# Layer 0 of a two-layer routed trunk: expert weights fetched as one 16 KB run per partition, with strided columns in the context's gate and up products

## The chip, the cores and the metric

The kernel runs on one core of one Trainium2 chip. The metric is device time in microseconds (us) of one execution, the median of several runs. TensorE is called PE here (its weight loads PEld), VectorE is DVE, ScalarE is ACT, GpSimd is POOL and SyncE is SP. All data is 32-bit float.

## The reference

A trunk of two layers works on 512 latent tokens and 256 context tokens of width 1024. Each layer is a token mixer and then a routed mixture of 16 experts; only layer 0 carries the context further, so layer 1 routes latent tokens alone. The change touches the mixture:

```python
def ec_moe(h, w_router, w_gate, w_up, w_down):
    B, T, D = h.shape
    cap = EC_FACTOR * T // N_EXPERTS          # 64 for the latent set, 32 for the context set
    aff = jax.nn.softmax(jnp.einsum('btd,de->bte', h, w_router, preferred_element_type=jnp.float32), axis=-1)
    gate, idx = lax.top_k(jnp.swapaxes(aff, 1, 2), cap)
    xe = jax.vmap(lambda hb, ib: hb[ib])(h, idx)
    hid = jax.nn.silu(jnp.einsum('becd,edf->becf', xe, w_gate)) * jnp.einsum('becd,edf->becf', xe, w_up)
    ye = jnp.einsum('becf,efd->becd', hid, w_down) * gate[..., None].astype(h.dtype)
    return jax.vmap(lambda ib, yb: jnp.zeros((T, D), yb.dtype).at[ib.reshape(-1)].add(yb.reshape(-1, D)))(idx, ye)
```

`h` is the normalised stream times a per-channel scale plus a shift (the modulation). Each expert has three 1024 x 1024 matrices, 12 MiB in all.

## The kernel before

Each engine has one instruction list, and semaphores order them. A layer is nine phases, each ended by a barrier of four engines (`phase_end`). Phase 6 merges the mixer's branches, phase 7 multiplies by `w_out`, phase 8 normalises, routes and picks the top tokens, and phase 9 is the loop over experts.

**Expert weights.** The six units of an expert are halves of 512 rows: gate 0 and 1, up 0 and 1, down 0 and 1, each 2 MiB in a slot of its own (`slot_ap(s)`). SP issues each unit (`expert_unit`, L2006 to L2013) as soon as PE has counted `unit_done` for the same unit of the expert before. `near_rows(l)` chooses how the 512 rows lie on the 128 partitions. In layer 1 it is true: partition p takes the four neighbouring rows 4p to 4p+3 (L2010). In layer 0 it is false: partition p takes rows p, 128+p, 256+p and 384+p (L2012):

```python
if near_rows(l):
    sp.dma_start(slot_ap(s), src.rearrange("o (p k) n -> p (o k n)", p=P)).then_inc(w_ready(s), 16)
else:
    sp.dma_start(slot_ap(s).rearrange("p (k n) -> p k n", k=4),
                 src.rearrange("o (k p) n -> p (o k) n", p=P)).then_inc(w_ready(s), 16)
```

**What must match it.** A product sums over partitions, so the other operand has to lie in the same order. The gathered tokens `xe` (96 rows in layer 0: 64 latent, 32 context; 64 rows in layer 1) are transposed by PE in eight steps (`gather_T`, L875); `rows_of(k)` hands PE either 128 neighbouring columns or, with near rows, every fourth column of a half. The hidden values `hidm` are transposed in four steps for the latent set (L935, every fourth column with near rows) and, in layer 0 only, in two steps for the context set (L942).

**One expert on PE in layer 0** (the loop at L908): gate for the latent set, gate for the context set, up for the latent set, up for the context set (`in_half`, L885), four transposes L935, eight transposes L875 for the next expert's tokens, two transposes L942, then down for both sets (`out_half`, L895). The latent set's 64 rows use two column halves of PE side by side, the context set's 32 rows four column quarters: quarter j of the context set holds columns 256j to 256j+255 of the product.

**Around PE.** DVE multiplies silu(gate) by up into `hidm` (L1728 latent, L1732 context), and at the top of its loop copies the expert's gains and target rows (L1712, L1713). In layer 0 the weighted results `ytm` are added to `moe_dram` by two accumulating scatters on POOL's queue (L1899: 128 packets of 2 KB, 128 of 1 KB); DVE's L1712 waits for the scatters of the expert before (`ig_free`). POOL also gathers the tokens two experts ahead (L1881). Layer 1 has no scatter: it places results by one-hot products on PE (L904).

**The modulation's columns.** The transposed tokens are scaled and shifted by per-partition columns. With near rows these columns must be reordered too: POOL writes `cA[1]` and `cS[1]` to `mod_dram` and reads them back permuted into `mxA`, `mxS` (L1862 to L1867, after the barrier of phase 6), and DVE waits for `mod_in` before it modulates.

Of the kernel before, what the change touches and what calls it, by code (L numbers as in the profile page):

```python
# [12 lines left out]
D, S, CTX, DEPTH = 1024, 512, 256, 2  # L13
TOK = S + CTX
P = 128
KD = D // P
# [58 lines left out]
def build(nc, A, out):  # L75
    ctx = ExitStack()
    with ctx:
# [5 lines left out]
        def sem(name):  # L83
            if name not in made:
                made[name] = ctx.enter_context(nc.semaphore(name))
            return made[name]

        def dram(name, shape):
            return nc.dram_tensor(name, shape, F32, kind="Internal").ap()
# [58 lines left out]
        ident = cst[:, CI:CI + P]  # L148
# [119 lines left out]
        hidm = cut(zone, 20992, None, 768)  # L268
# [10 lines left out]
        def bank(j):  # L279
            return PS[j // 2][:, (j % 2) * 512:(j % 2) * 512 + 512]  # L280
# [2 lines left out]
        xn_dram = [dram(f"xn_dram{l}", (TOK, D)) for l in range(DEPTH)]  # L283
        x_dram = [dram(f"x_dram{l}", (S, D)) for l in range(DEPTH)]
        moe_dram = [dram("moe_dram0", (TOK, D))]
        mod_dram = dram("mod_dram", (2, D, 2))
        g_dram = [dram(f"g_dram{l}", (D, 2)) for l in range(DEPTH)]
        u_dram = [dram(f"u_dram{l}", (64, P)) for l in range(DEPTH)]

# [82 lines left out]


        def near_rows(l):
            return l > 0

        SETS = [[(0, 0, 64, 2, 0), (1, 64, 32, 4, 512)], [(0, 0, 64, 2, 0)]]
        nslot = [96, 64]
# [32 lines left out]
        def _(pe):  # L411
            mm, tr = nc.tensor.matmul, nc.tensor.transpose
# [47 lines left out]
            for l in range(DEPTH):  # L460
                ph = NPH * l
                first = l == 0
                if first:

                    pe.wait_ge(sem("stage_in"), 80 * DEPTH)
                    for j in range(DEPTH):
                        i = tr(bank(0)[:, j * P:j * P + NP_ROWS], stage[j][0:NP_ROWS, :], ident[0:NP_ROWS, 0:NP_ROWS])
# [24 lines left out]
                for n, (src, k) in enumerate([(src, k) for src in (hi_r, lo_r) for k in range(KD)]):  # L492
                    q = k % 4
                    for _, t0, tw in both():
                        i = mm(PS[3][32 * q:32 * q + 32, t0:t0 + tw], gw[:, k, :], src[:, k, t0:t0 + tw].bitcast(F32),
                               start=(n < 4), stop=(n >= 12), skip_group_check=True)
# [45 lines left out]
                for u, name in enumerate(("qk", "v")):  # L542
                    banks = (QK_BANKS, V_BANKS)[u]
                    for half in range(2):
                        w = split_unit(l, name, half)
                        for t in range(NT):
                            if u and half == 0 and t:
                                pe.wait_ge(sem("proj_out"), l * PER["proj_out"] + t)
                            for k in range(4):
                                i = rows3(bank(banks[t]), 4 * half + k, k, t, w, half == 0 and k == 0, half == 1 and k == 3)  # L550
# [328 lines left out]
                def in_half(s, gi):  # L879
                    w = slot_ap(s).rearrange("p (k n) -> p k n", k=4)  # L880
                    _, c0, M, G, _ = SETS[l][gi]
                    W = D // G
                    for k in range(4 * (s % 2), 4 * (s % 2) + 4):
                        for j in range(G):
                            i = mm(bank(((2, 4), (3, 5))[s // 2][gi])[j * M:(j + 1) * M, 0:W], xeT[:, k, c0:c0 + M],  # L885
                                   w[:, k % 4, j * W:(j + 1) * W], start=(k == 0), stop=(k == KD - 1))
                    return i

                def out_half(s, gi):
# [18 lines left out]
                with pe.Fori(0, NE) as e:  # L908
                    pe.wait_ge(sem("xeT"), l * PER["xeT"] + e + 1)
                    for s in (0, 2):  # L910
                        if s == 2:
                            pe.wait_ge(sem("ytm"), l * PER["ytm"] + e + 1)
                            pe.sem_inc(sem("pe_turn"), 1)
                            if not first:
                                pe.wait_ge(sem("oh"), e + 1)
                                pe.sem_inc(sem("pe_turn"), 1)
                        for half in range(2):
                            if not first and s == 2:
                                place(e, 2 * half)
                                place(e, 2 * half + 1)  # L920
                            pe.wait_ge(w_ready(s + half), e * 16 + 16 * (moe_base[l][s + half] + 1))
                            pe.sem_inc(sem("pe_turn"), 1)
                            i = in_half(s + half, 0)
                            if not first:
                                i.then_inc(sem("unit_done"), 1)
                        if first:
                            i.then_inc(sem(("gate_L", "up_L")[s // 2]), 1)
                            for half in range(2):
                                in_half(s + half, 1).then_inc(sem("unit_done"), 1)
                    pe.wait_ge(sem("hid"), l * PER["hid"] + e + 2)  # L930
                    if not first:
                        pe.wait_ge(sem("oh_add"), 4 * e + 6)
                        pe.sem_inc(sem("pe_turn"), 1)
                    for b in range(4):
                        i = tr(bank(6)[:, b * P:(b + 1) * P], hidm[:, b:512:4] if near_rows(l) else hidm[:, b * P:(b + 1) * P], ident)  # L935
                    i.then_inc(sem("hid_T"), 1)
                    gather_T(e, 1)
                    if first:
                        pe.wait_ge(sem("hid_c"), e + 2)
                        pe.sem_inc(sem("pe_turn"), 1)  # L940
                        for b in range(2):
                            i = tr(bank(7)[:, b * P:(b + 1) * P], hidm[:, 512 + b * P:512 + (b + 1) * P], ident)  # L942
                        i.then_inc(sem("hid_Tc"), 1)
                    pe.wait_ge(sem("hidL"), l * PER["hidL"] + e + 1)
                    pe.sem_inc(sem("pe_turn"), 1)
                    for s in (4, 5):
                        pe.wait_ge(w_ready(s), e * 16 + 16 * (moe_base[l][s] + 1))
                        pe.sem_inc(sem("pe_turn"), 1)
                        i = out_half(s, 0)
                        if not first:  # L950
                            i.then_inc(sem("unit_done"), 1)
                    if first:
                        pe.wait_ge(sem("hidC"), e + 1)
                        pe.sem_inc(sem("pe_turn"), 1)
                        for s in (4, 5):
                            out_half(s, 1).then_inc(sem("unit_done"), 1)
# [346 lines left out]
        def _(dve):  # L1303
# [34 lines left out]
            for l in range(DEPTH):  # L1338
# [233 lines left out]
                for n, gi in enumerate(POOL_ORDER):  # L1572
                    w = WINDOWS[gi]
# [114 lines left out]
                dve.wait_ge(sem("xe_T"), l * PER["xe_T"] + 1)  # L1688
                V.tensor_copy(icur[0:ns, :], gidx[0:ns, 1:2]).then_inc(sem("icur"), 1)
                if near_rows(l):  # L1690
                    dve.wait_ge(sem("mod_in"), 32)
                modulate(0)

                def placed(e, t):
# [59 lines left out]
        def _(pool):  # L1754
# [16 lines left out]
            for l in range(DEPTH):  # L1771
# [89 lines left out]
                phase_end(pool, ph + 6)  # L1861
                if near_rows(l):  # L1862
                    for i, src in enumerate((cA[1], cS[1])):
                        pool.dma_start(mod_dram[i].rearrange("(k p) s -> p k s", p=P), src).then_inc(sem("mod_out"), 16)
                    pool.wait_ge(sem("mod_out"), 32)
                    for i, dst in enumerate((mxA, mxS)):
                        pool.dma_start(dst.rearrange("p (h k) s -> p h (k s)", h=2),  # L1867
                                       mod_dram[i].rearrange("(h p k) s -> p h (k s)", h=2, p=P)).then_inc(sem("mod_in"), 16)
                phase_end(pool, ph + 7)

                pool.wait_ge(sem("n2_xn"), l * NT + nt(l))
# [37 lines left out]
        def _(sp):  # L1909
# [20 lines left out]
            for l in range(DEPTH):  # L1930
# [83 lines left out]
                for s in range(6):  # L2014
# [2 lines left out]
                    elif s == 3:  # L2017
                        sp.wait_ge(sem("phase"), 4 * (NPH * l + 7))
                    expert_unit(0, s)
                if near_rows(l):  # L2020
                    sp.wait_ge(sem("phase"), 4 * (NPH * l + 8))
                    sp.dma_start(iota, A["iota"]).then_inc(sem("iota_in"), 16)
                with sp.Fori(1, NE) as e:
# [48 lines left out]
```

## Time and profile before

| what | value |
|---|---|
| median of 3 runs | 2666.94 us (2661.57 to 2669.48) |
| the profiled execution | 2666.26 us, span 2664.1 us |
| mean granted PE clock | 0.952 |
| PE busy | 2371.4 us, 89% |
| DVE, ACT, POOL busy | 701.8, 648.8, 571.5 us |
| bytes moved by DMA | 596.07 MB, mean 224 GB/s |
| chain that ended last | PE 69%, DMA 18%, DVE 4% |
| layer 0's experts | about 905 to 1454 us |
| layer 1's experts | about 2157 to 2640 us |

The span runs from the first to the last instruction; the execution's own time is 2.2 us longer. A busy share over the whole span mixes stages with different limits, so the two expert loops are read by themselves: by the chain of waits (what released each step), by the timeline of each engine and by what the DMA queues moved in a stretch. Queue q1 carries SP's loads, queue q0 POOL's gathers, scatters and stores.

### The profile page before, as it was taken

Reading aid. Unit: us, or ns where it says so; the run is one execution under the profiler, and the core shown is the slowest. Engines: PE = TensorE matmul, PEld = TensorE weight load, DVE = VectorE, ACT = ScalarE, POOL = GpSimd, SP = SyncE. Lnnn points to the kernel's source line nnn. Section 1 sums busy time; section 2 is a strip of 40 time slices with the busy share of each in tenths; the row PEclk is TensorE's granted clock in tenths of the full one; section 3 lists DMA queues with packets and bytes.
Section 4 is the critical chain, followed back from the end, with each engine's and each line's share of the span. In section 5 each row is a group of like instructions: output and inputs, shape, how many; then the busy total and the mean of one; then the engine's idle time right before and its main releaser. Section 6 shows DMA issues by size and latency. Waiting matters only on the chain.

```text
span 2664.1 us, 38786 instructions
## 1 busy us (share of the span) xinstructions
PE 2371.4 (89%) x16134; PEld 1546.6 (58%) x16134; DVE 701.8 (26%) x1415; ACT 648.8 (24%) x1134; POOL 571.5 (21%) x314
## 2 busy tenths in 40 slices
PE   3999979999988599999997599989999869988886
PEld 2778867888876244444443377867887623333332
DVE  3261065201023411111101425045121242222223
ACT  4253144311223011111111425233323311101001
POOL 1243231324510011111111214422466000000000
PEclk7999989999999799999998799999999889999998
DMA  6182440221323599999999336342333479999996
GB/s 235 63 287 64 122 107 21 72 72 48 103 95 131 205 387 390 390 390 389 390 389 363 103 125 245 91 103 58 97 115 121 166 291 410 406 414 416 415 415 246
DMA packets 179896, 596.07 MB, mean 224 GB/s; under 512 B 16041, under 2 KB 57393, under 8 KB 167153
## 3 DMA queue, kind: packets, MB, share of 16 engines
q1 hardware_dynamic: 166448, 563.29, 56.6%
q0 software_dynamic: 10304, 25.99, 3.6%
q10 hardware_dynamic: 3040, 5.31, 0.6%
q8 instruction: 77, 1.26, 0.2%
q14 instruction: 27, 0.21, 0.0%
HBM read 576.63 MB, written 21.07 MB: 224 GB/s over the span
## 4 chain that ended last, share of the span: by engine, by line
PE 69%; DMA 18%; DVE 4%; issue 4%; ACT 3%; SPq 1%; POOL 1%; DVEq 0%; POOLq 0%; ACTq 0%
PE ps L436 18%; PE ps L885 16%; DMA ring_lo<-in_w_gate 11%; PE ps L431 10%; PE ps L895 6%; PE ps L806 6%; PE ps L827 4%; DMA zone<-in_w_up 3%; DMA ring_lo<-in_ada_w 2%; PE ps L739 1%; PE ps L756 1%; PE ps L445 1%; PE ps L904 1%; DVE zone L1577 1%; PE ps L875 1%
## 5 line engine op out<-in xcount | busy, mean ns | idle before, releaser
L436 PE MATMUL ps<-hi_r,ring_r 128*128 128x512 f32 (+1 forms) x1792 | 474.7, 353 | 3.8 <-DVEq L353 2.0
L885 PE MATMUL ps<-ring_lo,zone 128*32 128x256 f32 (+1 forms) x3072 | 438.3, 492 | 31.8 <-DMA ring_lo<-in_w_gate 27.6
L436 PEld LDWEIGHTS ps<-hi_r,ring_r 128*128 128x128 f32 x1792 | 316.8, 190 | 52.3 <-ACTq L353 3.8
L885 PEld LDWEIGHTS ps<-ring_lo,zone 128*32 128x32 f32 (+1 forms) x3072 | 156.7, 124 | 307.5 <-issue 280.0
L1767 POOL TENSOR_TENSOR ring_r<-ring_lo,ring_r 128x2048 fp32r<-128x2048 f32 (+1 forms) x58 | 241.3, 4167 | 355.5 <-ACT ring_r L978 322.4
L436 PE MATMUL ps<-lo_r,ring_r 128*128 128x512 f32 (+1 forms) x896 | 315.4, 352 | 0.0
L895 PE MATMUL ps<-zone 128*64 128x512 f32 (+1 forms) x2048 | 287.6, 491 | 0.8
L431 PE MATMUL ps<-ring_r,hi_r 128*128 128x512 f32 x736 | 231.5, 396 | 0.0
L1881 POOL DMA_INDIRECT zone<-xn_dram,zone x36 | 40.5, 1125 | 853.3 <-DVE zone L1737 766.4
L895 PEld LDWEIGHTS ps<-zone 128*64 128x64 f32 (+1 forms) x2048 | 110.2, 124 | 161.4 <-issue 141.1
L436 PEld LDWEIGHTS ps<-lo_r,ring_r 128*128 128x128 f32 x896 | 169.9, 190 | 23.2
L431 PEld LDWEIGHTS ps<-ring_r,hi_r 128*128 128x128 f32 x736 | 136.4, 189 | 28.3 <-issue 0.8
L1603 DVE TENSOR_TENSOR zone<-zone,ps 128x768 f32<-128x768 f32 (+1 forms) x48 | 39.4, 821 | 428.7 <-ACT zone L1220 428.7
L885 PE MATMUL ps<-zone 128*32 128x256 f32 (+1 forms) x1024 | 146.8, 487 | 1.6 <-DMA zone<-in_w_up 1.6
L431 PE MATMUL ps<-ring_r,lo_r 128*128 128x512 f32 x368 | 144.3, 392 | 0.0
L1697 DVE TENSOR_TENSOR zone<-zone,ps 128x512 f32<-128x512 f32 x136 | 84.3, 682 | 199.8 <-PE ps L904 199.7
L806 PE MATMUL ps<-low_r,ring_r 128*128 128x512 f32 (+1 forms) x480 | 125.7, 354 | 0.0
L978 ACT ACTIVATE ring_r<-ring_lo 128x2048 fp32r<-128x2048 f32 x48 | 91.6, 1913 | 119.2 <-DMA ring_lo<-in_w_in 118.0
L885 PEld LDWEIGHTS ps<-zone 128*32 128x32 f32 (+1 forms) x1024 | 52.4, 123 | 89.0 <-issue 78.0
L1275 ACT ACTIVATE zone<-ps 128x512 f32<-128x512 f32 x32 | 19.1, 598 | 348.1 <-PE ps L935 348.1
L806 PE MATMUL ps<-upper_r,ring_r 128*128 128x512 f32 (+1 forms) x384 | 102.8, 354 | 0.0
L1220 ACT ACTIVATE zone<-ps 128x768 f32<-128x768 f32 (+1 forms) x48 | 33.7, 703 | 279.9 <-PE ps L806 279.8
(290 smaller groups left out, 2790.5 us busy)
## 6 DMA issues: line engine op xcount, KB each, us to landing
ring_lo<-in_w_gate SPq DMA_DIRECT2D x64, 2048.0 KB, 22.6
zone<-in_w_down SPq DMA_DIRECT2D x64, 2048.0 KB, 21.6
ring_lo<-in_w_up SPq DMA_DIRECT2D x32, 2048.0 KB
zone<-in_w_up SPq DMA_DIRECT2D x32, 2048.0 KB
ring_lo<-in_w_in SPq DMA_DIRECT2D x52, 1024.0 KB, 5.4
ring_lo<-in_ada_w SPq DMA_DIRECT2D x24, 2048.0 KB, 11.1
ring_lo<-in_w_branch SPq DMA_DIRECT2D x24, 512.0 KB, 6.4
zone<-v_dram SPq DMA_DIRECT2D x128, 64.0 KB, 2.0
```

The source lines that it names most:

```text
L431: i = mm(dst, a[:, k, t * P:(t + 1) * P], b[:, kk, :], start=start and n == 0, stop=stop and n == 2)
L436: i = mm(dst[:, t0:t0 + tw], b[:, kk, f * P:(f + 1) * P], a[:, k, t0:t0 + tw], start=start and n == 0, stop=stop and n == 2)
L806: i = mm(pb[:, t0:t0 + tw], w[:, k, (f % 2) * P:(f % 2 + 1) * P], b[:, k, t0:t0 + tw], start=(k == 0 and x == 0), stop=(k == KB - 1 and x ...
L827: i = mm(PS[2 + t % 2][:, j * 512:(j + 1) * 512], a[:, k, t * P:(t + 1) * P], b, start=(k == 0 and x == 0), stop=(k == KD - 1 and x == 2))
L885: i = mm(bank(((2, 4), (3, 5))[s // 2][gi])[j * M:(j + 1) * M, 0:W], xeT[:, k, c0:c0 + M], w[:, k % 4, j * W:(j + 1) * W], start=(k == 0), ...
L895: i = mm(bank((3, 5)[gi])[j * M:(j + 1) * M, 0:W], hidL[:, k % 4, k // 4, :] if gi == 0 else hidC[:, k % 2, k // 2, :], w[:, k % 4, j * W: ...
L978: A_(unit_hi(slot, ring_r), unit_lo(slot), ACT.Copy).then_inc(sem("w_hi"), 1)
L1220: A_(sg[f % 2][:, 0:TW(l)], PS[(f % 2) * 2 + 1][:, 0:TW(l)], ACT.Sigmoid).then_inc(sem("mg_sg"), 1)
L1603: V.tensor_tensor(dst[:, 0:TW(l)], sg[f % 2][:, 0:TW(l)], PS[(f % 2) * 2][:, 0:TW(l)], ALU.mult).then_inc(sem("mg_free"), 1)
L1697: i = V.tensor_tensor(xn[:, t, 512 * j:512 * j + 512], xn[:, t, 512 * j:512 * j + 512], bank(HOT_BANKS[t % 2][j]), ALU.add)
L1767: i = G.tensor_tensor(unit_lo(slot, ring_r)[:, x * w:x * w + w], unit_lo(slot)[:, x * w:x * w + w], unit_hi(slot, ring_r)[:, x * w:x * w + ...
L1881: G.indirect_dma_start(xe[0:ns, :], None, xn_dram[l][0:TW(l), :], bass.IndirectOffsetOnAxis(ap=icur[0:ns, 0:1], axis=0)).then_inc(sem("xe_ ...
```

## The change

`near_rows` becomes true for both layers, so layer 0's units too are loaded with four neighbouring rows (16 KB in one piece) to a partition. In layer 0 the token transposes then take every fourth column (L875), the latent hidden transposes every fourth column (L935), and the modulation's columns go through `mod_dram`, which now exists once per layer. The context set is handled with its four quarters: for gate and up, quarter j reads, of half j // 2 of the weight row, two neighbouring columns out of every four, beginning at the first or the third (j % 2); the two context transposes of `hidm` take every second column, which gives them the same row order as the down unit.

```diff
         def near_rows(l):
-            return l > 0
+            return True
...
                     for k in range(4 * (s % 2), 4 * (s % 2) + 4):
                         for j in range(G):
+                            cols = w[:, k % 4, j * W:(j + 1) * W]
+                            if gi:
+                                cols = w[:, k % 4, 512 * (j // 2):512 * (j // 2) + 512].rearrange("p (x y) -> p x y", y=4)[:, :, 2 * (j % 2):2 * (j % 2) + 2]
                             i = mm(bank(((2, 4), (3, 5))[s // 2][gi])[j * M:(j + 1) * M, 0:W], xeT[:, k, c0:c0 + M],
-                                   w[:, k % 4, j * W:(j + 1) * W], start=(k == 0), stop=(k == KD - 1))
+                                   cols, start=(k == 0), stop=(k == KD - 1))
...
                         for b in range(2):
-                            i = tr(bank(7)[:, b * P:(b + 1) * P], hidm[:, 512 + b * P:512 + (b + 1) * P], ident)
+                            i = tr(bank(7)[:, b * P:(b + 1) * P], hidm[:, 512 + b:768:2], ident)
...
                 if near_rows(l):
-                    dve.wait_ge(sem("mod_in"), 32)
+                    dve.wait_ge(sem("mod_in"), 32 * (l + 1))
...
                 if near_rows(l):
                     for i, src in enumerate((cA[1], cS[1])):
-                        pool.dma_start(mod_dram[i].rearrange("(k p) s -> p k s", p=P), src).then_inc(sem("mod_out"), 16)
-                    pool.wait_ge(sem("mod_out"), 32)
+                        pool.dma_start(mod_dram[l][i].rearrange("(k p) s -> p k s", p=P), src).then_inc(sem("mod_out"), 16)
+                    pool.wait_ge(sem("mod_out"), 32 * (l + 1))
...
-                if near_rows(l):
+                if l:
                     sp.wait_ge(sem("phase"), 4 * (NPH * l + 8))
                     sp.dma_start(iota, A["iota"]).then_inc(sem("iota_in"), 16)
```

PE, DVE and ACT keep every row in its place; the patterns of operands alone differ. POOL gains four small transfers in layer 0, between the end of the branch merge (phase 6) and the store of the normalised stream. POOL's list before, at that place:

```order
L1854 TENSOR_TENSOR zone<-zone 128x768 [waits mg_free] x2
L1859 TENSOR_TENSOR upper_r<-zone,low_r 128x2048 [waits br_hi]
L1854 TENSOR_TENSOR zone<-zone 128x768 [waits mg_free] x2
L1872 DMA xn_dram<-zone 128x6x1024 [waits phase,n2_xn]
L1881 DMA zone<-xn_dram,zone 96x1024 [waits zero_out,xn_out,phase]
```

and POOL's list now:

```order
L1857 TENSOR_TENSOR zone<-zone 128x768 [waits mg_free] x2
L1862 TENSOR_TENSOR upper_r<-zone,low_r 128x2048 [waits br_hi]
L1857 TENSOR_TENSOR zone<-zone 128x768 [waits mg_free] x2
L1867 DMA mod_dram<-small 128x8x2 [waits phase]
L1867 DMA mod_dram<-small 128x8x2
L1870 DMA small<-mod_dram 128x2x8 [waits mod_out]
L1870 DMA small<-mod_dram 128x2x8
L1875 DMA xn_dram<-zone 128x6x1024 [waits n2_xn,phase]
```

The four transfers stand ahead of the store, and the second pair waits for the first to land; line numbers below the edit are three higher than before. On SP the loads keep their order, and only their shape differs. Before, at the six first loads of layer 0's experts:

```order
L2012 DMA ring_lo<-in_w_gate 128x4x1024 [waits y] x2
L2012 DMA ring_lo<-in_w_up 128x4x1024 [waits y]
L2012 DMA zone<-in_w_up 128x4x1024 [waits phase]
L2012 DMA zone<-in_w_down 128x4x1024 x2
```

and now:

```order
L2013 DMA ring_lo<-in_w_gate 128x4096 [waits y] x2
L2013 DMA ring_lo<-in_w_up 128x4096 [waits y]
L2013 DMA zone<-in_w_up 128x4096 [waits phase]
L2013 DMA zone<-in_w_down 128x4096 x2
```

Each partition's four pieces of 1024 values have become one of 4096.

## Rows read from the trace of the kernel before

**Rows 1.** Stretches of both expert loops: busy us (instructions) by engine, PEclk, DMA share, GB/s

```profile
1320.00:1430.00 110.00, 108.22 (x977) 46.19 (x977) 12.38 (x33) 11.75 (x18) 12.15 (x9) 1.00 1.03 392
...
2300.00:2500.00 200.00, 175.85 (x804) 63.24 (x802) 49.38 (x95) 20.98 (x27) 8.08 (x6) 1.00 1.01 414
```

**Rows 2.** Chain that ended last, layer 0's experts: start us, us, what

```profile
929.24 10.68 PE ps L895 x96
...
1296.82 10.68 PE ps L895 x96
...
1355.44 7.29 PE ps L885 x80
...
1362.87 26.70 DMA zone<-in_w_up
...
1389.71 7.29 PE ps L885 x80
...
1432.76 2.28 PE ps L895 x9
```

**Rows 3.** Timeline, weight loads of the transposes, layer 0 then layer 1: start us, us

```profile
961.06 0.42 PEld L935 LDWEIGHTS ps<-cst,zone 128*128 128x128 f32 x4 [0.41 <-issue]
961.45 0.75 PEld L875 LDWEIGHTS ps<-cst,zone 96*128 96x128 f32 x8
962.14 0.23 PEld L942 LDWEIGHTS ps<-cst,zone 128*128 128x128 f32 x2
...
2233.28 0.56 PEld L935 LDWEIGHTS ps<-cst,zone 128*128 128x128 f32 x4 [1.92 <-issue]
2233.96 1.03 PEld L875 LDWEIGHTS ps<-cst,zone 64*128 64x128 f32 x8
2235.06 0.20 PEld L895 LDWEIGHTS ps<-zone 128*64 128x64 f32 x4
```

**Rows 4.** Source line L875, layer 0 then layer 1: ns of one, min/median/max

```profile
L875 PEld LDWEIGHTS ps<-cst,zone x112: 137/141/143, 961.5 to 1397.9; 96*128 96x128 f32 x112
...
L875 PEld LDWEIGHTS ps<-cst,zone x120: 192/215/217, 2206.2 to 2631.2; 64*128 64x128 f32 x120
```

**Rows 5.** Timeline of PE, layer 0: one half of the context set's up product

```profile
957.47 1.93 PE L885 MATMUL ps<-ring_lo,zone 128*32 128x256 f32 x32
```

**Rows 6.** Timelines of POOL and DVE, second expert: [idle before <-releaser]

```profile
943.78 1.55 POOL L1899 DMA_INDIRECT moe_dram<-zone  x1 [0.30 <-issue]
...
952.40 0.17 DVE L1712 COPY zone<-zone 128x2 f32 x1 [20.65 <-POOLq L1903]
...
957.59 0.69 DVE L1728 TENSOR_TENSOR zone<-zone,ps 128x512 f32<-128x512 f32 x1 [4.90 <-PE ps L885]
```

**Rows 7.** DMA queues, 947-949, 949.5-951.5, 2241-2245, 2246-2248 us: packets, MB, share of 16 engines

```profile
q0 software_dynamic: 99, 0.20, 54.5%
q1 hardware_dynamic: 97, 0.39, 51.5%
...
q0 software_dynamic: 135, 0.13, 39.4%
...
q0 software_dynamic: 68, 0.23, 21.4%
...
q1 hardware_dynamic: 53, 0.87, 102.0%
```

**Rows 8.** POOL's stores around the routing (timeline, line L1867, DMA issues, chain)

```profile
852.20 0.86 POOL L1872 DMA_DIRECT2D xn_dram<-zone  x1 [81.01 <-ACT zone L1005]
...
L1867 POOL DMA_DIRECT2D small<-mod_dram x2: 714/719/724, 2069.6 to 2070.3; - x2
...
L1864 POOL DMA_DIRECT2D mod_dram<-small x2: 893/901/909, 2057.2 to 2058.1; - x2
...
xn_dram<-zone POOLq DMA_DIRECT2D x1, 3072.0 KB, 21.5
...
896.68 4.16 DMA zone<-xn_dram,zone
```

More of the change, by code:

```diff
@@ L285, in build @@
         moe_dram = [dram("moe_dram0", (TOK, D))]
-        mod_dram = dram("mod_dram", (2, D, 2))
+        mod_dram = [dram(f"mod_dram{l}", (2, D, 2)) for l in range(DEPTH)]
         g_dram = [dram(f"g_dram{l}", (D, 2)) for l in range(DEPTH)]
@@ L1863, in _ @@
                     for i, src in enumerate((cA[1], cS[1])):
-                        pool.dma_start(mod_dram[i].rearrange("(k p) s -> p k s", p=P), src).then_inc(sem("mod_out"), 16)
-                    pool.wait_ge(sem("mod_out"), 32)
+                        pool.dma_start(mod_dram[l][i].rearrange("(k p) s -> p k s", p=P), src).then_inc(sem("mod_out"), 16)
+                    pool.wait_ge(sem("mod_out"), 32 * (l + 1))
                     for i, dst in enumerate((mxA, mxS)):
                         pool.dma_start(dst.rearrange("p (h k) s -> p h (k s)", h=2),
-                                       mod_dram[i].rearrange("(h p k) s -> p h (k s)", h=2, p=P)).then_inc(sem("mod_in"), 16)
+                                       mod_dram[l][i].rearrange("(h p k) s -> p h (k s)", h=2, p=P)).then_inc(sem("mod_in"), 16)
                 phase_end(pool, ph + 7)
```

## Prediction, written before the result

> **What bounds the kernel now.** I read the stretches first. In layer 1's expert loop the 16 DMA engines are full (share 1.01, 414 GB/s) and PE has gaps (175.85 us busy of 200). In layer 0's they are full as well (1.03, 392 GB/s), but PE hardly rests (108.22 of 110) [rows 1]. Which of the two ends last there is read from the chain: from the down product at 929.24 to the one at 1296.82 the 11 experts go by at (1296.82 - 929.24) / 11 = 33.42 us each with nothing but PE steps between. Only the last three wait for a transfer, and these take 1389.71 - 1355.44 = 34.27 us each [rows 2]. So loads need 34.27 us per expert and PE 33.42; the loads start some 10 us ahead, lose 0.85 per expert and are caught at the end. Without any transfer wait the last down product would start at 929.24 + 15 x 33.42 = 1430.5; it starts at 1432.76 [rows 2]. **2.3 us is all that faster loads can give PE in layer 0.** What the change costs PE counts 16 times.
>
> **Part 1, loads in 16 KB pieces: -2.3 us.** Layer 1's loads have this shape and move 414 GB/s against 392 [rows 1], so an expert's loads would take about 34.27 x 392 / 414 = 32.4 us, under PE's 33.42 and further under what it will be below. The waits at the end go, 2.3 us. If the loads did not get faster, the waits would still shrink, since PE becomes slower: 0 to -2.3. The loads' surplus is late nowhere else; PE is next.
>
> **Part 2, transposes: +6.4 us.** Layer 1 already has the strided ones. There the four weight loads of L935 take 0.56 us against 0.42 in layer 0, the eight of L875 1.03 against 0.75 [rows 3]: 0.42 us more for twelve. The single load is 215 ns against 141 [rows 4], so each run's last load carries some 0.07 us of tail that the next run may cover: low end 0.28. High end: from the first transpose to the step after the twelfth is 2235.06 - 2233.28 = 1.78 us in layer 1 and 962.14 - 961.06 = 1.08 in layer 0 [rows 3], 0.70 more; but in layer 1 there is a gap ahead of L875 (2233.84 to 2233.96) that layer 0 does not have, and 64 partitions instead of 96. The two context transposes (every second column) go with the dense ones, 0.23 for two [rows 3], at most 2 x 0.03 more. I take 0.40, near the sum of the rows. PE is the path and nothing covers it: 16 x 0.40 = 6.4 us (4.5 to 11.2). The eight before the loop run once; I leave them out.
>
> **Part 3, the context's gate and up products, strided: 0.** No row shows such a read. Near rows: 32 of these products take 1.93 us [rows 5], about 0.05 us each for 256 columns; as four column quarters run side by side, each has 0.2 us. With the stride it passes 16 bytes in every two columns, 128 times in 0.2 us, 1.56 ns a step. A strided weight load passes 16 bytes for every column, 128 in about 0.12 us (1.03 us for eight [rows 3]), 0.9 to 1.0 ns a step. PE has been seen to step faster than the product asks, so I take 0. The upper bound is that the halved use of what is read halves the pace: rival 2.
>
> **Part 4, the accumulating scatters beside 16 KB packets: +3 us.** DVE starts an expert with L1712, which waits for the last expert's scatters: the second is issued at 943.78 and L1712 runs at 952.40, then DVE idles 4.90 us until L1728 at 957.59 [rows 6]. L1728 ends at 958.28 and PE asks for it at 961.06 [rows 3, 6]. The slack is 4.90 + 2.78 = 7.7 us.
> While the scatter runs, the queues take turns: 99 packets of q0 beside 97 of q1 in 2 us; a scatter packet holds an engine 0.545 x 32 / 99 = 0.176 us when it is 2 KB, 0.394 x 32 / 135 = 0.093 when 1 KB (its short completion writes among them) [rows 7]. An engine has eight of each. At 32 / 99 = 0.323 us and 32 / 135 = 0.237 us a turn that is 4.5 us now. A 16 KB packet (0.87 MB / 53) holds an engine 1.02 x 32 / 53 = 0.616 us [rows 7], so a turn becomes 0.79 and 0.71 us, and the scatters take 12.0 us: 7.5 later, against 7.7 of slack. One more turn for a completion write, or a late first turn, adds 0.6 each. PE would then wait 0 to 1.0 us per expert; I take 0.2, near the lower end, where the sum itself lands: 15 x 0.2 = 3 (0 to 15).
>
> **Part 5, the tail: -1 us.** The last scatters run beside loads that are late today. If the loads are ahead, they run alone: own times 8 x (0.176 + 0.093) = 2.2 us instead of 4.5 [rows 7], so 0 to -2.3, and I take -1.
>
> **Edits at nothing.** POOL's four transfers: in layer 1 the first is issued at 2057.2 and the last at 2070.3 [rows 8], some 16 us with its landing; in layer 0 POOL idles 81.01 us before its store at 852.20 [rows 8], which covers them; uncovered they would delay the store by those 16 us. The store itself (issued 852.20, 21.5 us) is done at 873.7 and read at 896.68 [rows 8]; beside longer packets it can double before it is felt. Layer 1, DVE and ACT: no step changes.
>
> **Sum** against the profiled execution (2666.26 us; the median, 2666.94, is 0.7 above): -2.3 + 6.4 + 0 + 3 - 1 = +6. On the median: **2673 us**, +0.23%. Low ends: -2.3 + 4.5 + 0 - 2.3 = 0. High ends: 0 + 11.2 + 15 + 0 = +26. A measurement can tell about 0.3%, 8 us, from no change, so this is a forecast of no measurable change, on its slow side.
>
> **Rival 1, slower: the scatters come well after PE's request.** Gathers in layer 1 go slower beside 16 KB packets than turns of 0.79: 68 packets in 4 us, 64 / 68 = 0.94 us each [rows 7]. At that pace 16 scatter packets take 15.1 us, 10.6 later than now; PE waits 10.6 - 7.7 = 2.9 us in 15 experts, 44 us instead of part 4's 3: **2714 us**. It decides from 7.7 us of delay on; the sum stands 0.2 below. Against it: scatter packets are shorter than the gather's 4 KB ones, and a pause of q1 between two units would let several pass. The Trainium skill (DMA: Bandwidth & Descriptors, section SWDGE vs HWDGE vs iDMA) speaks against the change here: an engine changes queues only at the end of a packet, preferably no longer than 4096 bytes. By that rule the four times longer packets are themselves the fault; layer 1's trace shows 16 KB packets whose neighbours get one turn each, which bears the rule out, and the 2714 is what it gives.
>
> **Rival 2, slower: strided reads of the moving operand cost.** 128 of the context's products per expert at 0.05 us are 6.2 us; at half pace that is 6.2 x 16 = 99 us: **2772 us**, and a tenth of it already passes 8 us in all. For it: strided weight loads do cost. Against it: the step rates above. The Trainium skill (SBUF — State Buffer, section Door 1: The DMA port swizzle) says that two accesses to the same 16 bytes are needed for full pace and that each crossing into new ones costs something; by its first half the pairs are free, by its second they are not, and by both the single columns of part 2 pay, as the trace shows (215 against 141 ns). No run here shows the pairs.
>
> **Rival 3, no cost at all:** the transposes' extra time is covered as in no row of layer 1, or the scatters pass in pauses, and the loads' gain stays: -2.3 - 2.3 = -4.6, **2662 us**, or any value up to the forecast. PE is busy without a break, so a gain of over 8 us has no source that I can see.
>
> **Rival 4, the loads stay in 4 KB packets** in layer 0: parts 2 and 3 alone, and the loads are hidden by the slower PE: 2667 + 6.4 - 2.3, **2671 us**. Layer 1's packets with the same pattern speak against it.
>
> **Chances.** Forecast 0.55, its range 2667 to 2693; three in ten of it pass 8 us. Rival 1 0.15, rival 2 0.12, rival 3 0.12, rival 4 0.06. Slower by over 0.3%: 0.55 x 0.3 + 0.15 + 0.12 = 0.43. Faster by over 0.3%: a third of rival 3, 0.04. The same: 0.53. The range runs from rival 3's 2662 to rival 1's 2714 and leaves out most of rival 2 and a little at either end.
>
> **What would show it.** In layer 0: no transfer on the chain between experts; L875's loads near 1.0 us and L935's near 0.56; 0.05 us per strided product; L1712 some 7 us later in its expert, and L935 waiting for L1728 by a few tenths of a us; a cadence of 33.8 to 34.0 us. The forecast is wrong if L885 stretches (rival 2), if L935 waits for whole us (rival 1), or if the cadence stays at 33.4 (rival 3).

## The result, and the profile after

The changed kernel takes 2671.52 us (median of 17 runs, 2667.44 to 2678.51) against 2666.57 for the kernel before in the same runs (17 runs, 2660.85 to 2674.22): ratio 1.0021, 95% interval 1.0012 to 1.0030. That is 5 us slower and inside the 0.3% that the prediction called no measurable change; predicted were 2673 us, 2662 to 2714.

The profiled execution of the changed kernel took 2678.51 us, the longest of its runs, with a span of 2676.4 us, 12.3 more than before. 5.88 us of that are there before layer 0's experts begin (first expert product at 910.80, before at 904.92), and they are no cost of the change: 5.73 stand already in the branch merge (POOL's L1857 begins at 762.60, as L1854 before at 756.87), ahead of the first edit, POOL's new transfers, which add nothing; and one and the same variant, profiled twice below, began at 909.46 and at 907.12. From the first expert product to the first product after the loop (L445) it is 1469.77 - 910.80 = 558.97 us, before 1458.11 - 904.92 = 553.19: **+5.78**. This stretch, "the loop" below, is what I compare. The granted clock in it is 1.00 in both kernels until the last down product is under way (to 1437 and 1451 us) and 0.74 in both from there to L445, most of which PE spends waiting for the last scatter.

The stretches, columns as in [rows 1]: PE has no gap left in layer 0, and the rate is no higher, since PE now sets it.

```profile
1320.00:1430.00 110.00, 110.00 (x962) 45.55 (x954) 11.52 (x30) 14.08 (x21) 15.26 (x11) 1.00 1.01 392
```

The chain that ended last (start us, us, what): one expert from the middle, then the end of the loop. It answers to [rows 2].

```profile
1321.21 21.58 PE ps L888 x189
1342.79 0.68 PE ps L938 x4
1343.47 0.94 PE ps L875 x8
1344.40 0.27 PE ps L945 x2
1344.67 10.61 PE ps L898 x96
...
1461.24 4.16 DMA moe_dram<-zone
...
1469.77 3.69 PE ps L445 x64
```

No transfer stands between experts any more, not even in the last three. Every expert from the second to the last but one takes 21.58 + 0.68 + 0.94 + 0.27 + 10.61 = 34.08 us. The same five steps before, with the last scatter of the loop:

```profile
1274.09 21.22 PE ps L885 x192
1295.31 0.59 PE ps L935 x4
1295.89 0.66 PE ps L875 x8
1296.55 0.22 PE ps L942 x2
1296.77 0.05 issue
1296.82 10.68 PE ps L895 x96
...
1447.20 6.55 DMA moe_dram<-zone
```

Three things stand out. The transposes grew by 0.09 + 0.28 + 0.05 = 0.42 us, as predicted. The gate and up products grew by 0.36 us, which the prediction put at nothing. The last scatter landed 2.4 us sooner (4.16 against 6.55): while it runs, q1 starts 640 packets in the kernel before and none in the changed one, whose loads are through. Where the 0.36 lies, the timeline of PE shows: the context's products take 2.02 us for 32, against 1.93 [rows 5]; an expert has four such groups, 4 x 0.09 = 0.36.

```profile
964.23 2.02 PE L888 MATMUL ps<-ring_lo,zone 128*32 128x256 f32 x32
...
966.06 1.99 PE L888 MATMUL ps<-zone 128*32 128x256 f32 x32
```

The scatters of the first expert and what waits for them (timelines of POOL, DVE and PEld, second expert), to be read against [rows 6]:

```profile
950.35 1.55 POOL L1902 DMA_INDIRECT moe_dram<-zone  x1 [0.30 <-issue]
...
965.64 0.17 DVE L1715 COPY zone<-zone 128x2 f32 x1 [27.21 <-POOLq L1906]
...
965.87 0.69 DVE L1731 TENSOR_TENSOR zone<-zone,ps 128x512 f32<-128x512 f32 x1
...
967.98 0.56 PEld L938 LDWEIGHTS ps<-cst,zone 128*128 128x128 f32 x4 [0.43 <-issue]
```

L1715 runs 965.64 - 950.35 = 15.3 us after the second scatter's issue; before it was 952.40 - 943.78 = 8.6. That is 6.7 us later, where the prediction had worked out 7.5. DVE's 4.90 us of idle time before the multiplication are gone, but L1731 ends at 966.56 and PE asks for it at 967.98: 1.4 us are left, and PE does not wait. This is the latest scatter of the loop: for the fourteen after it L1715 runs 9.6 to 13.8 us after the issue (over all fifteen the median is 11.2; before, 8.3 to 8.6), L1731 again starts when PE's products let it, and 2.95 us are left. The queues at two moments (packets, MB, share of 16 engines; 955 to 957 us, then 958 to 960):

```profile
q1 hardware_dynamic: 41, 0.67, 86.4%
q0 software_dynamic: 44, 0.09, 24.3%
...
q1 hardware_dynamic: 42, 0.61, 72.6%
q0 software_dynamic: 156, 0.15, 46.4%
```

First the queues take turns, 44 scatter packets beside 41 weight packets, 16 x 2 / 41 = 0.78 us a turn, as worked out. Between the two q1 pauses: from 957.5 to 958.5 us it is at 14.4%, and 117 scatter packets start in that one microsecond. From 960 on q1 is nearly full again (92.5% or more in each microsecond), and q0 starts one or two packets a microsecond, the last after 965: L1715 waits for these few. The Trainium skill (DMA: Bandwidth & Descriptors, section SWDGE vs HWDGE vs iDMA) has an engine change queues only at the end of a packet; the turns agree, the damage that rival 1 drew from it did not come.

### The profile page after: what moved, and what is told of

It reads as the page before. It is cut to its first block, busy times and chain, and to the rows that moved or that the text cites. A ratio compares the mean times of both kernels' runs of the same rounds, so it can differ in the third digit from the quotient of the medians.

```text
span 2676.4 us, 38790 instructions
## 1 busy us (share of the span) xinstructions
PE 2382.4 (89%) x16134; PEld 1548.0 (58%) x16134; DVE 700.8 (26%) x1415; ACT 648.9 (24%) x1134; POOL 575.0 (21%) x318
## 4 chain that ended last, share of the span: by engine, by line
PE 72%; DMA 15%; DVE 5%; issue 4%; ACT 3%; SPq 1%; POOL 0%; DVEq 0%; POOLq 0%; ACTq 0%
PE ps L436 18%; PE ps L888 17%; DMA ring_lo<-in_w_gate 11%; PE ps L431 10%; PE ps L898 7%; PE ps L806 6%; PE ps L827 4%; DMA ring_lo<-in_ada_w 2%; PE ps L739 1%; PE ps L756 1%; PE ps L445 1%; PE ps L875 1%; PE ps L907 1%; DVE zone L1580 1%; PE ps L730 1%
## 5 line engine op out<-in xcount | busy, mean ns | idle before, releaser
L888 PE MATMUL ps<-ring_lo,zone 128*32 128x256 f32 (+1 forms) x3072 | 444.6, 498 | 33.6 <-DMA ring_lo<-in_w_gate 29.3
L888 PEld LDWEIGHTS ps<-ring_lo,zone 128*32 128x32 f32 (+1 forms) x3072 | 157.0, 123 | 314.5 <-issue 283.0
L898 PEld LDWEIGHTS ps<-zone 128*64 128x64 f32 (+1 forms) x2048 | 103.1, 124 | 165.7 <-issue 143.4
L888 PE MATMUL ps<-zone 128*32 128x256 f32 (+1 forms) x1024 | 148.0, 491 | 0.0
L888 PEld LDWEIGHTS ps<-zone 128*32 128x32 f32 (+1 forms) x1024 | 51.8, 122 | 88.7 <-issue 76.1
L1223 ACT ACTIVATE zone<-ps 128x768 f32<-128x768 f32 (+1 forms) x48 | 33.8, 703 | 280.1 <-PE ps L806 280.0
```

Of the source, the lines that this page charges most:

```text
L898: i = mm(bank((3, 5)[gi])[j * M:(j + 1) * M, 0:W], hidL[:, k % 4, k // 4, :] if gi == 0 else hidC[:, k % 2, k // 2, :], w[:, k % 4, j * W: ...
L1223: A_(sg[f % 2][:, 0:TW(l)], PS[(f % 2) * 2 + 1][:, 0:TW(l)], ACT.Sigmoid).then_inc(sem("mg_sg"), 1)
```

## The experiments

All times are medians beside the kernel before on the same chip, the ratio is to the kernel before among the same runs. "Expert" is the step from one expert's first product to the next one's, in the middle of the loop; "loop" is read as above.

| kernel | expert, us | loop, us | time, us | ratio to before (interval) |
|---|---|---|---|---|
| before | 33.41 | 553.19 | 2666.57 | |
| changed | 34.07 | 558.97 | 2671.52 | 1.0021 (1.0012 to 1.0030) |
| 1 long loads alone | 33.41 | 548.57 | 2661.34 | 0.9980 (0.9968 to 0.9992) |
| 2 strides alone | 34.07 | 558.86 | 2670.36 | 1.0007 (0.9995 to 1.0020) |
| 3 dense products | 33.71 | 553.13 | 2667.48 | 0.9996 (0.9982 to 1.0009) |
| 4 dense transposes | 33.77 to 33.82 | 554.42 | 2668.79 | 1.0003 (0.9993 to 1.0013) |
| 5 one column in four | 41.38 | 676.04 | 2785.92 | 1.046 (1.043 to 1.049) |
| 6 more on q0, 16 KB loads | 34.07 to 34.36 | 562.34 | 2672.89 | 1.0023 (1.0011 to 1.0036) |
| 7 more on q0, 4 KB loads | 34.07 | 564.83 | 2681.55 | 1.0053 (1.0037 to 1.0070) |
| 8 down in 8 KB runs | 33.71 | 552.98 | 2665.06 | 0.9993 (0.9984 to 1.0002) |
| 9 the same again | 33.71 | 553.25 | 2665.14 | 0.9992 (0.9981 to 1.0002) |
| 10 and tokens stored in order | 33.50 | 550.11 | 2669.61 | 1.0012 (1.0004 to 1.0021) |
| 11 8, and hidden written in order | 33.57 | 550.79 | 2665.49 | 0.9988 (0.9979 to 0.9998) |
| 12 down alone, hidden in order | 33.41 | 549.77 | 2663.33 | 0.9982 (0.9972 to 0.9992) |

### 1 to 4: the change taken apart

Theory 1: PE is the path, and each strided read costs it. Rival: the scatters beside 16 KB packets. These four, and 5 and 7, leave out part of the matching order, so they add up wrong rows and layer 1 routes on other values; layer 0 routes ahead of its experts, and its loop does the same work.

1, in the kernel before:

```diff
-                    if near_rows(l):
+                    if True:
                         sp.dma_start(slot_ap(s), ...
```

> Layer 0's units come in 16 KB pieces as in the changed kernel, but every pattern on PE, DVE and POOL is the kernel before's; the sums over partitions in layer 0's experts therefore pair wrong rows. Theory 1 (the change's price is PE's strided patterns alone, 0.36 us per expert in the context's gate and up products and 0.42 us in the transposes; its gain is the 2.3 us of transfer waits and 2.4 us in the last scatter): a cadence of 33.4 us per expert without transfer waits, about 4.7 us faster than before, 2662 us. Rival (the 16 KB packets cost: the scatters beside them, or PE's reads slowed by them): a cadence near the changed kernel's 34.07 and its time, 2671 us.

2, in the changed kernel:

```diff
-                    if near_rows(l):
+                    if l:
                         sp.dma_start(slot_ap(s), ...
```

> The changed kernel's strided patterns on PE and its modulation columns, but layer 0's units loaded in 4 KB pieces as before; wrong rows are paired as above. Theory 1: PE sets 34.07 us per expert, the loads need 34.27, so their lead of some 10 us loses 0.2 per expert and is never used up: no transfer wait, the last scatter as slow as before, 16 x 0.66 - 2.3 = 8 us slower than before, 2675 us. Rival (packets cost): at or under the time before, 2664 to 2667 us.

3, in the changed kernel (the four column quarters read 256 neighbouring columns again):

```diff
-                            if gi:
+                            if False:
                                 cols = ...
```

> The changed kernel with the context's gate and up products reading 256 neighbouring columns again (the context's hidden values then stand in the wrong order for the down product). Theory 1: L888's run of 21.58 us falls to 21.2, cadence 33.7 us, 16 x 0.36 = 5.8 us faster than the changed kernel, 2666 us. Rival (the stride of the products is free, and L888 is slower for the packets): no change from 2671.5 us.

4, in the changed kernel:

```diff
-    hidm[:, b:512:4] if near_rows(l) else hidm[:, b * P:(b + 1) * P]
+    hidm[:, b:512:4] if l else hidm[:, b * P:(b + 1) * P]
-    hidm[:, 512 + b:768:2]
+    hidm[:, 512 + b * P:512 + (b + 1) * P]
```

and `rows_of` in the same way.

> The changed kernel with layer 0's transposes of tokens and hidden values reading neighbouring columns again (wrong order for the products). Theory 1: the weight loads of the transposes fall from 211 to 220 ns back to about 141, cadence 33.65 us, 16 x 0.42 = 6.7 us faster than the changed kernel, 2665 us. Rival (they are covered): no change from 2671.5 us.

The loads alone save 553.19 - 548.57 = **4.62 us**. Put the transposes back in (3 against 1): 553.13 - 548.57 = **4.56**. Put the products back in (the changed kernel against 3): 558.97 - 553.13 = **5.84**. The three steps lead from one kernel to the other, so their sum is +5.78 by construction; what tests them is the other order, in which the products come back first (4 against 1): 554.42 - 548.57 = 5.85. So neither cost depends on the other.

That the scatters have no share in the loop is read from 1 and 3 themselves. Beside 16 KB packets alone (1) every expert of the middle takes 33.41 to 33.44 us, as before. The delay is there: in all experts but the last, DVE's first copy runs 15.0 to 15.7 us after the second scatter's issue, longer than in the changed kernel, where q1 pauses more deeply (its lowest microsecond in the seventh expert is at 13.7%, in 3 at 44.2, in 1 at 51.4). But the multiplication still ends 0.7 to 1.5 us before PE asks for it. Timelines of POOL and DVE in 3:

```profile
1354.23 1.55 POOL L1902 DMA_INDIRECT moe_dram<-zone  x1 [0.31 <-issue]
...
1369.66 0.17 DVE L1715 COPY zone<-zone 128x2 f32 x1 [27.26 <-POOLq L1906]
```

2 has the loop of the changed kernel with the loads of the kernel before (558.86 against 558.97): beside a slower PE the faster loads have nothing to give. That is a miss: expected were 8 us over the kernel before, with the last scatter as slow as there; the loop is 5.67 over it, and the last scatter lands in 4.14 us, though the loads keep their 4 KB pieces: they are through all the same, and q1 starts no packet while it runs. So it is being ahead of PE that shortens the end, by faster loads or by a slower PE. The chain of 2:

```profile
1457.82 4.14 DMA moe_dram<-zone
```

The chain of 3, one expert (start us, us, what):

```profile
1316.76 21.22 PE ps L888 x192
1337.97 0.68 PE ps L938 x4
1338.65 0.94 PE ps L875 x8
1339.59 0.27 PE ps L945 x2
1339.85 10.61 PE ps L898 x96
```

L888 is back at 21.22. The transposes are 0.42 longer than before, and the expert only 33.71 - 33.41 = 0.30, since the 0.05 us of issue ahead of the down product is gone and this product is 0.07 shorter. For 16 experts 4.8, of which the loop shows 4.56.

### 5: what a strided moving read costs

In the changed kernel:

```diff
-    cols = w[:, k % 4, 512 * (j // 2):...].rearrange("p (x y) -> p x y", y=4)[:, :, ...]
+    cols = w[:, k % 4, j:1024:4]
```

> The changed kernel, but the context's gate and up products read every fourth column (each column quarter one column in four) in place of two of four; the context's hidden columns come in another order, with which the rest does not go. Measured so far: 32 products take 2.02 us with pairs against 1.93 with neighbouring columns, 0.36 us an expert. A product of 256 columns enters a new group of four columns 64 times when dense, 128 times with pairs, 256 times with single columns. Theory A (each group entered costs): the cost grows from 64 more entries to 192 more, threefold, so 2.20 us for 32 products, 1.1 us an expert in place of 0.36, and some 11 us above the changed kernel, 2683. Theory B (a fixed price for a strided read, whatever the stride): 2.02 us as with pairs, an expert of 34.07 us, 2672. Theory C (what counts is how much of each group is used, and a quarter is under some limit that a half still meets): far more than threefold, 3.9 us or over for 32 products.

Near theory C (3.9 or over), and no gentle slope (timeline of PE, two of the four groups of an expert):

```profile
1219.23 3.83 PE L888 MATMUL ps<-ring_lo,zone 128*32 128x256 f32 x32
1222.87 3.85 PE L888 MATMUL ps<-zone 128*32 128x256 f32 x32
```

Dense 1.93 us, two of four columns 2.02, one of four 3.83: twice the time, and the kernel is 117 us slower than the changed one in the loop (676.04 - 558.97). The Trainium skill (SBUF — State Buffer, section Door 1: The DMA port swizzle) says that full pace needs two accesses to the same 16 bytes. For the moving operand these rows agree, but for the 5% that pairs cost. For the weight loads they do not: with every second column a group of four is also used twice, and the load is as slow as with every fourth. Source lines of the changed kernel, ns of one, min/median/max (every fourth, then every second column; before, 137/140/144 and 140/141/143):

```profile
L938 PEld LDWEIGHTS ps<-cst,zone x64: 196/211/222, 933.9 to 1445.3; 128*128 128x128 f32 x64
...
L945 PEld LDWEIGHTS ps<-cst,zone x32: 220/221/223, 935.3 to 1446.5; 128*128 128x128 f32 x32
```

### 6 and 7: more on POOL's queue

Both add one store of 256 KB ahead of each expert's scatters, 6 to the changed kernel and 7 to experiment 2:

```diff
+                        pool.dma_start(junk_dram, cst[:, 0:512]).then_inc(sem("junk_out"), 16)
```

> The changed kernel with one more store of 128 packets of 2 KB (constants, to a scratch tensor nobody reads) on POOL's queue ahead of each expert's two scatters in layer 0. If a POOL packet takes one turn with a 16 KB packet (0.79 us), the scatters land some 7 us later than the 15 to 19 us into the expert that they need now, L1731 starts at 22 to 26 us, after PE asks for it at 21.6, and PE waits 1 to 6 us in each expert: 2690 to 2750 us. If the landing has no such deadline: 2671 us.

> The same store with the strided patterns on PE but loads in 4 KB pieces. A turn is 0.35 us, so the scatters land 3 to 4 us later than the 13 us into the expert of the kernel before, well ahead of PE's request at 21.6 us: no wait, the time of strides_only, 2670 us, within noise. If the store cost time by itself and not by the length of its neighbours, it would be as slow as its 16 KB twin.

Both missed, on opposite sides. In 6 the scatters land in 12.3 us (median over both of an expert) against 10.6. DVE's first copy runs 15.8 to 16.3 us after the second scatter's issue in all experts but the last (median 16.1 against 11.2), and in nearly every expert PE now waits for the multiplication behind it (waits of PE and of its weight loads: engine, line, waited for: us in total, times, longest):

```profile
PE ps L939 <- DVE zone L1732: 0.2, 1, 0.2
PEld ps L939 <- DVE zone L1732: 7.2, 14, 0.7
```

The weight load has some 0.43 us of idle time ahead of it in the changed kernel too (6.5 us for 15, put down to issue there), so of the 7.2 about 14 x 0.43 = 6.0 are not the scatters' and 1.2 are. The store goes out in packets of about 4 KB, four to an engine (q0 from 951.4 to 954.2 us: 69 packets, 0.26 MB), some 3 us of turns at 0.78, where the expectation had counted twice as many packets and 7 us. So the delay does come up to PE's request, and costs it a tenth of a us an expert; why it goes no further is not shown. The loop is 3.4 us longer; by the steps between experts 1.4 of that lies before the last expert starts, near the 1.2, and the rest at the end, where the scatters now follow a store. Rival 1's mechanism acts here, at a small part of the 44 us that it was priced at.

7 lost more, at another place (timeline of PE, the last three experts):

```profile
1366.72 3.65 PE L889 MATMUL ps<-zone 128*64 128x512 f32 x16 [0.16 <-DMA zone<-in_w_up]
...
1401.52 3.65 PE L889 MATMUL ps<-zone 128*64 128x512 f32 x16 [0.49 <-DMA zone<-in_w_up]
...
1436.38 3.65 PE L889 MATMUL ps<-zone 128*64 128x512 f32 x16 [0.56 <-DMA zone<-in_w_up]
```

256 KB at the 391 GB/s of this stretch take 0.67 us. The loads that needed 34.27 us an expert [rows 2] now need some 34.9 against PE's 34.07, fall 0.87 behind per expert, nearly the 0.85 of the kernel before, and are caught in the same last three experts. With 16 KB runs (6) no unit is waited for. That is what long runs are worth beside a slower PE: headroom, not time. Of the 9 us between the times of 6 and 7 the loop shows only 2.5; 7 has 3 runs, and the rest stays open.

### 8 to 12: keep the long loads, leave out the strides

8, in the changed kernel: down's units as two runs of 8 KB, which lets each context quarter keep neighbouring columns; the hidden transposes then read every second column.

```diff
+    if l == 0 and s >= 4:
+        sp.dma_start(slot_ap(s).rearrange("p (a m) -> p a m", a=2),
+                     src.rearrange("o (a p b) n -> p (o a) (b n)", a=2, p=P)).then_inc(w_ready(s), 16)
```

> The same without the stored order: token transposes read every fourth column. Theory 1: cadence 33.65 to 33.7 us, 2666 to 2667 us, about the time before. Rival (a stride of two costs a transpose as much as a stride of four, or 8 KB pieces are slower): 33.75 us or more, 2668 us.

> The version with down's units in two runs of 8 KB once more, on the same chip and among the same runs of the kernel before, to set the one above against it: 2665 us by either theory, an expert of 33.71 us.

As expected both times: the products' 5.8 us are gone, the transposes remain, and the time cannot be told from the one before.

10 adds to 8 that the normalised tokens are stored with their columns in the units' order, so that L875 reads neighbouring columns.

```diff
-    A_(xn[:, t, :], x_sb[:, t, :], ACT.Copy, scale=rstd[:, t:t + 1])
+    A_(xn[:, t, :].rearrange("p (h k q) -> p h k q", h=2, k=4),
+       x_sb[:, t, :].rearrange("p (h q k) -> p h k q", h=2, k=4), ACT.Copy, scale=rstd[:, t:t + 1])
```

and DVE's half of them in the same way.

> A version meant to keep the fast loads without the strides that cost: gate and up units in 16 KB pieces, the down units in two 8 KB pieces per partition (rows 2p and 2p+1 of each 256), so that the context's gate and up products read neighbouring columns and the hidden transposes every second column; and the normalised stream is stored with its columns already in the units' order, so that the eight token transposes read neighbouring columns. Theory 1 (0.36 us of products and some 0.24 of the eight transposes are saved per expert): cadence 33.45 us, no transfer waits, 16 x 0.6 = 9.6 us under the changed kernel less some 1 us for the strided writes ahead of the routing, 2663 us, 0.9985 of before. Rival (the written order costs as much as the transposes saved): 2666 us.

A miss: the loop fell by 2.87 us against 8, to 550.11, as hoped, but the time rose. The permuted copy stands on the chain ahead of the routing. Timeline of ACT, 8 and then 10:

```profile
852.92 3.23 ACT L1008 ACTIVATE zone<-x_sb,small 128x1024 f32<-128x1024 f32 x3 [0.45 <-DVEq L1356]
```

```profile
854.31 6.14 ACT L1010 ACTIVATE zone<-x_sb,small 128x1024 f32<-128x1024 f32 x3 [0.44 <-DVEq L1364]
```

ACT pays 2.9 us for three tiles in layer 0 and 1.9 us for two (4.12 in place of 2.19) in layer 1, where PE has nothing to gain. Less the 2.87 of the loop that makes 2 us; the medians differ by 4.55, and the rest stays open. The stride was moved from PE to another engine, and there it lay on the path too.

11 instead lets DVE write the hidden values in the units' order, in 8:

```diff
-    V.tensor_tensor(hidm[:, 0:512], gsil[:, 0:512], bank(3), ALU.mult)
+    V.tensor_tensor(hidm[:, 0:512].rearrange("q (a b p) -> q a p b", a=2, b=2),
+                    gsil[:, 0:512].rearrange("q (a p b) -> q a p b", a=2, b=2),
+                    bank(3).rearrange("q (a p b) -> q a p b", a=2, b=2), ALU.mult)
```

> The version with down's units in two runs of 8 KB, and in layer 0 DVE writes the hidden activations with their columns already in the units' order, so that the hidden transposes read neighbouring columns again. Theory 1 (a stride costs PE only, where PE is the bound; what DVE pays for it lies beside the products): DVE's two multiplications grow from 0.69 and 0.42 us by up to the 1.55 that the stored tokens' permuted write cost DVE (2.08 to 3.22 us for three), to 1.07 and 0.65, and have 2.8 and 0.8 us of room before PE asks for them; the hidden transposes return to 0.59 and 0.22 us a step from 0.63 to 0.70 and 0.27, so the expert falls from 33.71 to about 33.57 us and the time by some 2 us, to 2663. Rival: the strided write comes late for the transposes, which then wait; the expert stays at 33.7 or grows.

The expert fell to 33.57 as expected. DVE's multiplication grew from 0.69 to 1.10 us beside the products, where nobody waits for it (timelines of DVE and PE):

```profile
1327.45 1.10 DVE L1732 TENSOR_TENSOR zone<-zone,ps 128x512 f32<-128x512 f32 x1 [2.66 <-PE ps L888]
...
1330.92 0.66 PE L938 MATMUL ps<-cst,zone 128*128 128x128 f32 x4
```

The time, 2665.49, did not show the 2 us against 9 (2665.14); at this size only the loop does.

12 is the kernel before with two edits only: down's loads of 8 and DVE's write of 11. Gate and up stay in runs of 4 KB, so the tokens need no new order, and POOL's transfers of the modulation stay in layer 1.

> The kernel before with two edits in layer 0 alone: down's units come as two runs of 8 KB a partition, and DVE writes the hidden activations with their columns in the units' order; gate and up stay in runs of 4 KB, so that token transposes, products and hidden transposes all read neighbouring columns as before. Theory 1 (the loads' gain needs only some of the bytes in longer runs, since the last three experts of before wait for 1.4 us in all, and PE pays nothing where nothing it reads has a stride): every expert 33.41 us, with no wait of PE for a unit, DVE's multiplications 1.10 and 0.61 us beside the products, from the first product of the loop to the first of what follows it some 549 to 550 us (553.19 before, 548.57 with all loads long and no stride), so some 2663 us. Rival: a third of the bytes in longer runs moves the rate too little; gate and up still fall behind, the last experts wait as before, and the time is 2666.5.

```profile
1342.90 21.22 PE ps L885 x192
1364.12 0.59 PE ps L935 x4
1364.70 0.66 PE ps L875 x8
1365.36 0.22 PE ps L942 x2
1365.58 0.05 issue
1365.63 10.68 PE ps L895 x96
```

The chain of one expert is that of the kernel before, step for step, and the last three experts no longer wait: a third of the bytes in longer runs (395 GB/s in the stretch, 398 with all of them) is enough. 2663.33 us, ratio 0.9982 (0.9972 to 0.9992): **some 0.2% less than the kernel before**, small but with an interval clear of 1, and clear of the changed kernel's 1.0012 to 1.0030. It is all that the loads had to give but some 1 us of the loop (549.77 against 548.57).

## Why the prediction was right, and where its terms were not

The sum, +6, met +5.78 in the loop and +5 in the medians, because its misses cancel: part 3 came out 5.84 too low, parts 2, 4 and 5 together some 6 too high. What bounds the kernel was understood; that the number fits so closely is luck. By the prediction's own sign, "wrong if L885 stretches", the mechanism of its sum failed: this step went from 21.22 to 21.58 us, and the expert to 34.07, over the 33.8 to 34.0 foretold.

- **What bounds the kernel** held: experiment 1, which changes nothing but the loads, gains at the end of the loop and nowhere else.
- **Parts 1 and 5, -2.3 and -1**: measured together -4.62. The waits of the last three experts went as worked out; the tail gave its whole low end, 6.55 to 4.16 us, in place of the -1 chosen, by the mechanism given (loads that are through). Experiment 2 shows that beside the slower PE loads in 4 KB pieces give as much.
- **Part 2, +6.4**: the steps grew by 0.42 an expert, as the rows of layer 1 had said (0.40 taken). What failed is "PE is the path and nothing covers it": 0.12 came back in the down product and its issue, and the term is 4.56, at the low end given. The context's two transposes, put at 2 x 0.03 at most, measured 0.05.
- **Part 3, 0: wrong.** The step that failed is "PE has been seen to step faster than the product asks, so I take 0", a pace carried over from weight loads to the moving operand. Measured are 0.09 us in 1.93 for 32 products, 5.84 us in all. It is rival 2's mechanism at a seventeenth of its price; its half pace is real, but belongs to single columns (experiment 5), not to pairs. The 0.05 us a product that both took was low as well: the row gives 1.93 / 32 = 0.060, and half pace cost 676.04 - 553.13 = 122.9 us in the loop, not 99.
- **Part 4, +3**: measured 0. The delay was sized well where it is longest (6.7 us against 7.5 in the second expert, and about as much in experiments 1 and 3). In the second expert 1.4 us of slack remained in place of 0.2: the delay is 0.8 shorter, and the slower products bring PE's request 0.36 later. In the other experts the delay is smaller still (9.6 to 13.8 us in place of 15.3); a pause of q1, which the text put against rival 1 and did not use in its own term, fits that and is seen in the queues of the second.
- **Rivals 1, 3 and 4** did not come: PE waits for no scatter, the strides cost, and the 16 KB packets are there.

## What to carry to other kernels

Find how much there is to win before paying for it: here 4.6 us of waits at the end of the loop, against a cost that recurred in 16 experts on the engine that was already full. Part of a faster transfer can be all that is needed (a third of the bytes in experiment 12); take the part whose order costs nothing. A stride that must be paid is best paid by an engine that idles beside the work (DVE's write in experiment 12), and it has to be checked that this engine is not on the path just there (ACT in experiment 10).

## What the runs showed that was not expected

- Moving operand of PE, 32-bit, 256 columns: 1.93 us for 32 products when dense, 2.02 with two of every four columns, 3.83 with one of four.
- A weight load of 128 columns takes 140 ns when dense, 211 with every fourth column and no less, 221, with every second.
- A permuted copy of three tiles of 128x1024 costs ACT 6.14 us in place of 3.23, and DVE 3.22 in place of 2.08.
- Scatters on POOL's queue beside 16 KB packets land in 10.6 us (median; 15.1 at most) instead of 8.2, and in 12.4 (15.5 at most) where PE is as fast as before (experiment 1); a store of 256 KB ahead of them makes the 10.6 into 12.3 (16.1 at most).
